# A down projection in fp32r parts inside the gate/up loop of a one-layer decoder trunk

**Trace summary.** The page is one execution under the profiler, slowest core; times in us unless marked ns, Lnnn a source line. Parts: engine busy times, 40 slices in busy tenths (PEclk is TensorE's granted clock), DMA queues, the critical chain, the costliest instruction groups (busy, mean ns, idle before and its releaser), DMA issues.

```text
span 283.6 us, 5629 instructions; the slowest of 8 cores (281.8 to 283.6 us)
## 1 busy us (share of the span) xinstructions
PE 271.7 (96%) x2127; PEld 259.9 (92%) x2127; DVE 103.2 (36%) x227; ACT 64.6 (23%) x129; POOL 39.5 (14%) x44
## 2 busy tenths in 40 slices
PE   7699999999999999999999999999999999999980
PEld 7599999999999889999999999999999999999980
DVE  1266647573463474055641142222222221000003
ACT  4466424322123120003124330000000002101010
POOL 2353036430000053004112000000000000001000
PEclk9999999999999999999999999999999999999996
DMA  6996213292402009999999999999999999930002
GB/s 148 294 334 212 77 39 109 59 283 105 146 4 76 0 16 236 243 349 320 357 328 319 53 82 307 318 339 330 338 346 315 297 331 340 329 143 2 0 0 75
DMA packets 18386, 56.70 MB, mean 200 GB/s; under 512 B 3380, under 2 KB 3896, under 8 KB 18360
## 3 DMA queue, kind: packets, MB, share of 16 engines
q1 hardware_dynamic: 17920, 55.29, 65.6%
q10 hardware_dynamic: 440, 1.06, 1.9%
HBM read 55.22 MB, written 1.12 MB: 199 GB/s over the span
## 4 chain that ended last, share of the span: by engine, by line
PE 92%; DMA 3%; DVE 1%; ACT 1%; SPq 0%; issue 0%; DVEq 0%; ACTq 0%
PE ps L1098 36%; PE ps L1179 31%; PE ps L1385 14%; PE ps L1328 5%; DMA ring<-w_kv 3%; PE ps L1259 2%; DVE kv_lo L743 0%; ACT kv_hi L586 0%; PE ps L1107 0%; PE ps L1186 0%; DVE rstd L1085 0%; PE ps L1317 0%; PE ps L1286 0%; PE ps L1278 0%; PE ps L1266 0%
## 5 line engine op out<-in xcount | busy, mean ns | idle before, releaser
L1179 PE MATMUL ps<-kv_hi,xh_mov 128*128 128x512 f32 x336 | 62.8, 322 | 2.3 <-ACT xh_mov L598 1.4
L1179 PEld LDWEIGHTS ps<-kv_hi,xh_mov 128*128 128x128 f32 x336 | 51.7, 188 | 7.7 <-issue 2.9
L1098 PE MATMUL ps<-xn,more 128*128 128x129 f32 x446 | 50.6, 274 | 0.0
L1098 PEld LDWEIGHTS ps<-xn,more 128*128 128x128 f32 x446 | 50.2, 191 | 0.0
L1179 PE MATMUL ps<-kv_lo,xh_mov 128*128 128x512 f32 x168 | 35.5, 320 | 0.2 <-DVE kv_lo L743 0.2
L1179 PEld LDWEIGHTS ps<-kv_lo,xh_mov 128*128 128x128 f32 x168 | 27.7, 188 | 2.9 <-issue 0.4
L1098 PE MATMUL ps<-xn,ring 128*128 128x129 f32 x256 | 28.9, 274 | 0.0
L1098 PEld LDWEIGHTS ps<-xn,ring 128*128 128x128 f32 x256 | 28.7, 191 | 0.0
L1385 PE MATMUL ps<-hid,more 128*128 128x129 f32 x236 | 26.7, 274 | 0.0
L1385 PEld LDWEIGHTS ps<-hid,more 128*128 128x128 f32 x236 | 26.5, 191 | 0.0
L1074 DVE TENSOR_TENSOR gu<-ps,rstd 128x258 f32<-128x258 f32 x22 | 9.4, 426 | 43.7 <-PE ps L1098 43.5
(11 more groups left out here) (225 smaller groups left out, 251.9 us busy)
## 6 DMA issues: line engine op xcount, KB each, us to landing
more<-w_gu SPq DMA_DIRECT2D x28, 512.0 KB, 19.1
ring<-w_gu SPq DMA_DIRECT2D x16, 512.0 KB, 19.5
more<-w_down SPq DMA_DIRECT2D x11, 512.0 KB, 18.6
ring<-w_quo SPq DMA_DIRECT2D x8, 512.0 KB, 5.6
more<-w_out SPq DMA_DIRECT2D x8, 512.0 KB, 15.8
ring<-w_kv SPq DMA_DIRECT2D x7, 516.0 KB, 11.4
xh_raw<-x_hist SPq DMA_DIRECT2D x5, 512.0 KB, 3.8
ring<-w_down SPq DMA_DIRECT2D x5, 512.0 KB, 19.2
```

What stands on the lines that cost most here:

```text
L1098: ins = pe.matmul(out, w[:, i, :], mov(k), start=begin and i == 0, stop=end and i == len(ks) - 1)
L1179: ins = pe.matmul(out, tokens(j, x, k), c(w[:, k]), start=first and head, stop=last and w is kv_lo)
```

**Old kernel.**

| what | value |
| --- | --- |
| time, median of 3 runs | 285.09 us (284.36 to 323.64) |
| time of the profiled execution | 285.12 us, span 283.6 us |
| TensorE matmul busy | 271.7 us (96% of the span) |
| VectorE / ScalarE / GpSimd busy | 103.2 / 64.6 / 39.5 us |
| moved by DMA | 56.70 MB, 200 GB/s on average |
| chain that ended last | TensorE 92%: gate/up and input 36%, history 31%, down 14% |
| 160 to 236 us (gate/up) | TensorE 76.00 us busy, VectorE 22.53, ScalarE 9.49, DMA share 1.02, 290 GB/s |
| 20 to 70 us (history) | TensorE 50.00 us busy, VectorE 29.02, ScalarE 19.45, DMA share 0.41, 134 GB/s |

**Task.**

```python
D_MODEL = 1024; D_FF = 2816; CHUNK = 128
def rmsnorm(x, g):
    xf = x.astype(jnp.float32)
    r = xf * lax.rsqrt(jnp.mean(xf * xf, axis=-1, keepdims=True) + EPS)
    return (r * g.astype(jnp.float32)).astype(x.dtype)
...
    hn = rmsnorm(x, g_mix)
    proj = jnp.einsum('btd,dc->btc', hn, w_in).astype(jnp.float32)
    ...   # mLSTM heads and multi-scale pooling give mix
    x = x + jnp.einsum('btc,cd->btd', mix, w_out).astype(x.dtype)
    h2 = rmsnorm(x, g_ffn)
    a = jnp.einsum('btd,df->btf', h2, w_gate)
    bu = jnp.einsum('btd,df->btf', h2, w_up)
    x = x + jnp.einsum('btf,fd->btd', jax.nn.silu(a) * bu, w_down).astype(x.dtype)
    return x, ...
y_prompt = rmsnorm(xp, g_final)      # and y_sample likewise
```

**Change tried.** The down projection moves into the gate/up loop. Its weights are laid out as 22 chunks [128 channels of f, 1024]; the hidden tile of 128 tokens is held and the weights move, 2 x 512 columns, accumulating over f in two PSUM banks as [token, channel]. Hidden tile and weights are each split into an fp32r high part (ScalarE) and a low part (VectorE), and three of the four products are taken. The residual enters through eight matmuls with the identity. The sample token's down projection is a running product on VectorE, summed over partitions by eight one-column matmuls. The last norm is by rows, with the squares summed by ScalarE's accumulator. From f = 3 on gate and up read a normalised input, and the separate normalisation of their result is dropped. History norms come from a second, row-major load of the history tokens (7 x 512 KB), squared and summed by ScalarE; the VectorE and TensorE sums for them are gone. The slots fall from 24 to 22.

```diff
-J_DOWN = J_GU + 2 * FT
-DOWN_PARTS = ((0, 8), (8, 16), (16, FT))
-NCH = J_DOWN + len(DOWN_PARTS) * KT
+FFN_CHUNKS = 3
+NCH = J_GU + FFN_CHUNKS * FT
-NMORE = (4, 7, 5)
+NMORE = (4, 3, 5)
...
+            def load_rows(j):
+
+                if j == 1:
+                    sp.wait_ge(*at("own_ssq"))
+                elif j:
+                    sp.wait_ge(row_ssq, j if j == HT - 1 else j - 1)
+                sp.dma_start(x_rows[ROWS_IN[j]], x_rows_d[j]).then_inc(rows_at[ROWS_IN[j]], 16)
...
-            def hist_square(j):
...
-                act.activation(sq_h, xh_raw[:, j % 3], ACT.Square).then_inc(xh_sq, 1)
+            def row_squares(j):
+
+                act.wait_ge(rows_at[ROWS_IN[j]], 16 * ROWS_IN[:j + 1].count(ROWS_IN[j]))
+                act.activation(x_rows[ROWS_IN[j]], x_rows[ROWS_IN[j]], ACT.Square, accum_out=hist_ssq[:, j:j + 1]).then_inc(row_ssq, 1)
...
+            def wd_high_part(f):
+
+                act.wait_ge(*chunk_in(j_down(f)))
+                if f >= 3:
+                    act.wait_ge(down_done, f - 2)
+                act.activation(wd_hi[:, f % 3, :], raw_chunk(j_down(f)), ACT.Copy).then_inc(wd_high, 1)
+
+            wd_high_part(0)
+            wd_high_part(1)
...
             for f in range(FT):
...
+                    act.wait_ge(gate_done, f + 1)
+                    act.activation(sig[:, f % 2, :], ps[:, GU_BANK[f % 3], 0:N], ACT.Sigmoid).then_inc(sig_done, 1)
+                act.wait_ge(hid_done, f + 1)
+                if f >= 3:
+                    act.wait_ge(down_done, f - 2)
+                act.activation(hid_hi[:, f % 3, :], hid[:, f % 3, CHUNK], ACT.Copy).then_inc(hid_high, 1)
+                if f + 2 < FT:
+                    wd_high_part(f + 2)
...
+            for i in range(2):
+                act.wait_ge(half_done, i + 1)
+                act.activation(xn2n[:].rearrange("p k t -> p (k t)")[:, i * W:(i + 1) * W], ps[:, Y_BANK + i, :], ACT.Square,
+                               accum_out=y_part[:, i:i + 1]).then_inc(ev["y_squared"], 1)
...
-            def hist_sum(j):
...
-                dve.tensor_reduce(hist_ssq[:, j % 2, :], sq_h.rearrange("p k t -> p t k"), AX.X, ALU.add).then_inc(xh_ssq, 1)
...
+            def wd_low_part(f):
+
+                dve.wait_ge(wd_high, f + 1)
+                if f >= 3:
+                    dve.wait_ge(down_done, f - 2)
+                dve.tensor_tensor(wd_lo[:, f % 3, :], raw_chunk(j_down(f)), wd_hi[:, f % 3, :].bitcast(F32), ALU.subtract)\
+                   .then_inc(wd_split, 1)
+
+            def sample_part(f):
...
+                    ins = dve.scalar_tensor_tensor(out=acc_s[:], in0=raw_chunk(j_down(f)), scalar=h_s, in1=acc_s[:],
+                                                   op0=ALU.mult, op1=ALU.add)
+                ins.then_inc(s_prod, 1)
...
+                else:
+                    dve.wait_ge(sig_done, f + 1)
+                    dve.tensor_tensor(prod[:, s, :], ps[:, b, 0:N], sig[:, s, :], ALU.mult).then_inc(gu_prod, 1)
...
+                    dve.tensor_tensor(hid[:, f % 3, :], ps[:, b + 1, 0:N], prod[:, s, :], ALU.mult).then_inc(hid_done, 1)
+                if f == 0:
+                    dve.tensor_tensor(xn2n[:], xn2[:], across(rstd2[:], KT), ALU.mult).then_inc(ev["x_normed"], 1)
...
+                dve.tensor_tensor(hid_lo[:, f % 3, :], hid[:, f % 3, CHUNK], hid_hi[:, f % 3, :].bitcast(F32), ALU.subtract)\
+                   .then_inc(hid_split, 1)
+                sample_part(f)
+                if f + 2 < FT:
+                    wd_low_part(f + 2)
...
-            def sum_squares(j):
...
+            def down(f):
+
+                pe.wait_ge(hid_split, f + 1)
+                pe.wait_ge(wd_split, f + 1)
...
+                terms = ((hid_hi, wd_hi), (hid_hi, wd_lo), (hid_lo, wd_hi))
...
+                for (h, w), i in order:
+                    first, last = f == 0 and (h, w) == terms[0], f == FT - 1 and (h, w) == terms[-1]
+                    ins = pe.matmul(ps[:, Y_BANK + i, :], h[:, f % 3, :], w[:, f % 3, i * W:(i + 1) * W], start=first, stop=last)
...
+            def residual():
+
+                for n in range(KT):
+                    pe.matmul(ps[:, Y_BANK + n // H, n % H * P:(n % H + 1) * P], own(n)[:, CHUNK], ident, start=False, stop=False)
+
+            def sample_sums(ns):
+
+                for n in ns:
+                    ins = pe.matmul(ps[:, S_BANK, n:n + 1], acc_s[:, n * P:(n + 1) * P], ones[:, 0:1], start=True, stop=True)
+                return ins
...
-            for n in range(KT):
-                for part, (a, b) in enumerate(DOWN_PARTS):
...
-                        ins = pe.matmul(out, w[:, f - a, :], hid[:, f, :], start=f == 0, stop=f == FT - 1)
...
+                if f == DOWN_FIRST:
+                    down(0)
+                if f >= DOWN_FIRST and f < FT - 1:
+                    down(f - 1)
+            residual()
+            down(FT - 2)
...
+            sample_sums(range(0, S_BEFORE))
+            down(FT - 1)
+            sample_sums(range(S_BEFORE, KT)).then_inc(ev["s_reduced"], 1)
```

More of the change, by code:

```diff
@@ L106 @@
     "pe_decode": "s_den s_num h_turned s_ssq",
-    "pe_norms": "ffn_ssq y_ssq",
+    "pe_norms": "ffn_ssq s_reduced s_y_ssq",
 }
@@ L121, in trunk_program @@
     x_hist_d = inp("x_hist", [HT, P, KT, P])
+    x_rows_d = inp("x_rows", [HT, P, D])
     vecs_d = inp("vecs", [P, NVEC])
@@ L129, in trunk_program @@
     w_gu_d = inp("w_gu", [2 * FT, P, KT, P])
-    w_down_d = inp("w_down", [KT, P, FT, P])
+    w_down_d = inp("w_down", [FT, P, D])
+    g_row_d = inp("g_row", [P, D])
     C_d = inp("state_C", [P, H, P])
-    y_d = outp("y", [P, KT, N])
+    y_d = outp("y", [P, D])
+    y_s_d = outp("y_s", [P, KT])
     C_end_d = outp("C_end", [P, H, P + 1])
@@ L195, in trunk_program @@
     small = place("small", [P, 8, H])
-    hist_ssq = place("hist_ssq", [P, 2, P])
+    y_part = place("y_part", [P, 5])
+    s_part = place("s_part", [P, 3])
+    s_out = place("s_out", [P, 3, KT])
+    hist_ssq = place("hist_ssq", [P, HT])
     s_row = place("s_row", [H, 8])
@@ L243, in trunk_program @@
     at[0] = own_at
-    hid_f = place("hid_f", [P, 2, N])
+    wd_hi = place("wd_hi", [P, 3, D], F32R)
+    wd_lo = place("wd_lo", [P, 3, D], F32R)
+    hid_hi = place("hid_hi", [P, 3, P], F32R)
+    hid_lo = place("hid_lo", [P, 3, P], F32R)
+    hid = place("hid", [P, 3, N])
+    prod = place("prod", [P, 2, N])
     sig = place("sig", [P, 2, N])
-    hid = place("hid", [P, FT, N])
     more.append(place("more_1", [P, NMORE[1], KT * P]))
@@ L252, in trunk_program @@
     x_total = place("x_total", [P, N])
-    y_total = place("y_total", [P, N])
     root = place("root", [P, 1])
-    y_g = place("y_g", [P, KT, N])
-    y_out = place("y_out", [P, KT, N])
+    xn2n = place("xn2n", [P, KT, N])
     more.append(place("more_2", [P, NMORE[2], KT * P]))
@@ L301, in trunk_program @@
         rows_out, rows_in = sem("rows_written"), sem("rows_in")
-        xh_hi, xh_lo, xh_sq, xh_ssq, xh_sum = (sem(n) for n in ("xh_hi", "xh_lo", "xh_sq", "xh_ssq", "xh_sum"))
+        xh_hi, xh_lo, row_ssq = (sem(n) for n in ("xh_hi", "xh_lo", "row_ssq"))
+        rows_at = [sem(f"row_in{i}") for i in range(2)]
         w_hi, w_lo = sem("w_hi"), sem("w_lo")
@@ L307, in trunk_program @@
             "unit_done", "s_added", "unit_evac", "o_evac", "pool_evac"))
-        out_done, resid, x_gained, x_sq, x_added, y_added = (sem(n) for n in (
-            "out_done", "resid", "x_gained", "x_sq", "x_added", "y_added"))
+        out_done, resid, x_gained, x_sq, x_added = (sem(n) for n in (
+            "out_done", "resid", "x_gained", "x_sq", "x_added"))
         gate_done, gu_done, gu_norm, sig_done, gu_prod, hid_done = (sem(n) for n in (
             "gate_done", "gu_done", "gu_norm", "sig_done", "gu_prod", "hid_done"))
-        down_part, down_done, x_final, y_sq, y_gained, y_ready = (sem(n) for n in (
-            "down_part", "down_done", "x_final", "y_sq", "y_gained", "y_ready"))
+        hid_high, hid_split, wd_high, wd_split, s_prod, down_done, half_done = (sem(n) for n in (
+            "hid_high", "hid_split", "wd_high", "wd_split", "s_prod", "down_done", "half_done"))
+        g_tok_in = sem("g_tok_in")
         def chunk_used(j):
@@ L324, in chunk_used @@
                 return out_done, j - J_OUT + 1
[L325 to L331, removed]
+            f, part = divmod(j - J_GU, FFN_CHUNKS)
+            return (gate_done, gu_done, s_prod)[part], f + 1
         def chunk_dims(j):
@@ L373, in hist_vg, with j_down @@
             return ps[:, b + 1:b + 3, 0:VG]
+        def j_down(f):
+            return J_GU + FFN_CHUNKS * f + 2
         def weights(j):
@@ L401, in trunk_program @@
         TOTAL_COL = 64
-        SSQ_COL = 2 * N
-        DOWN_BANK = (7, 0, 2, 3, 4, 5, 1, 7)
+        Y_BANK = 6
+        S_BANK, S_SSQ_BANK = 2, 3
+        RAW_FROM = 3
+        DOWN_FIRST = 2
+        S_BEFORE = 4
         block = ctx.enter_context(nc.Block())
@@ L429, in source @@
```

(154 more changed lines are left out.)

83 lines of the change are left out of this document (28 added, 55 removed).

**Effect.** The kernel now needs 1.5% less time.

The changed kernel takes 280.39 us (median of 6 runs, 279.75 to 281.8), against 284.49 us for the kernel before beside it: a ratio of 0.9852, interval [0.9826, 0.9877]. That is 1.5% faster, where 275 us was forecast. One run of the kernel before, of 323.64 us, was in a slower state and is left out of the ratio. (Two corrections to what is said ahead of the prediction: the slots fall from 24 to 20, since 8 + 4 + 3 + 5 are 20, and not to 22; and the lowest rate of the kernel before from 170 to 241 us is 297 GB/s, and the rate falls to near zero only behind 255 us.)

The account below looks back on a forecast made before the run. TensorE was taken to bound the kernel where the change acts. Terms of -10 (down), +1.8 (residual), +1.6 (sums), -1.4 (history) and -2 (closing chain) summed to -10, so 275 us, range 270.5 to 280.5.

Parts of the forecast that it names:

- The step that failed: Gate/up and down loop: per f, VectorE's 3.2 us and ScalarE's 1.7 fit under TensorE's 5.0; latency hidden, down one f late.
- The price of a down step: Down projection: 352 fp32 passes, 39.8 us, become 132 fp32r matmuls at 0.225 to 0.235 us, about 30 us; gain 10 us.
- The added matmuls: New on TensorE: eight residual matmuls, 0.226 us each, 1.8 us, and eight one-column sums, about 1.6 us.
- The end: Closing chain, 9 us from the last down matmul: the 0.97 us reciprocal becomes a single column's; about 2 us less.
- The history part: History phase: seven small sums of squares leave TensorE, about 1.4 us back.
- the prediction's terms for it: Gate/up and down stretch: -10 us for the down projection, +1.8 for residual matmuls, +1.6 for one-column sums.
- The rival named in the prediction: Gate/up and down loop: weights wanted at 315 GB/s; at 290, 119 us not 109, ending at 285; no separate chance given.

**Why the prediction was wrong.**

**The main cause of the measured outcome.** The change removes about 9 us of work and chain from the end of the kernel, but TensorE stalls where the down steps begin. The down steps of the first two hidden tiles, f = 0 and f = 1, stand back to back behind gate/up of f = 2, while VectorE delivers the two low parts of the hidden tile 3.8 us apart and one step takes 1.5 us. TensorE waits 2.1 us ahead of the second step on seven cores. Two cores, the slowest among them, wait 2.1 and 1.4 us ahead of the first step too, behind a late start of ScalarE whose cause is open. On three cores, with the slowest again, TensorE then runs 1.5 to 1.6 us longer at the lower clock; a fourth had the lower clock inside the wait and lost nothing more by it. With the down steps each one or more f later, and the same matmuls otherwise, the kernel took 276.62 us where the changed one took 280.39 us: 3.8 us of a possible gain of 8 went into this one place.

**The step that failed.** The prediction held that VectorE (3.2 us per f) and ScalarE (1.7 us) fit under TensorE's 5.0 us and that the down step comes one f late, so that their latency is hidden; it put the waits of TensorE in the loop at nothing. In the steady loop this is true: from 180 to 262 us TensorE is busy for 82.00 of 82 us. It says nothing of the first two steps, where the schedule puts two down steps into one f, and where VectorE still has the 1.23 us normalisation of the input ahead of the first low part, and a sample product and a weight's low part of 0.75 and 1.22 us before it even starts on the second tile. A budget of rates was used where an order of arrival was needed. With only the second down step and those after it moved one f later (one behind again from f = 12 on), the kernel took 276.70 us. The gain of 4.1 us is under half of the 10 us that were forecast. That 280.39 us still lies inside the stated range, by 0.1 us, is luck: the range had no term for a wait of TensorE or for its clock.

**The clock.** A fall of the granted clock was no term of the prediction. With nine matmuls, whose result is not used, in the place of the 2.1 us wait, so that the second down step started just as late, the granted clock stayed at 1.00 on all cores from 166 to 184 us and the time was 279.27 us instead of 280.39. The profile of that kernel has no wait ahead of the first down step either, so these 1.1 us are the clock and that first wait together, and their shares are not shown. The other 2.6 us of the 3.8 came back when the second step moved; the traces show 2.2 us of it, 3.69 us from one step to the next less the 1.47 that a step takes. The Trainium skill, "TensorE: Matmul & The Clock Gate", Part 1, says that the array's clock is gated by how busy the engine has been recently. The trace of the slowest core agrees, with 0.51 of the full clock from 174 to 176 us behind the stretch from 168 to 172 us in which TensorE was busy for 1.88 of 4 us; core 6 was busy for 1.94 us of the same 4 and kept 1.00.

**The price of a down step** was the right mechanism, a little mis-sized. Taken over were 22 old steps at 39.4 us in all (235.3 to 274.7 us). A new f takes 4.96 us and a gate/up pair alone took 3.57 us before (182.09 to 185.66 us between two tiles), so a down step adds 1.39 us, 0.23 us for each of its six matmuls of 512 columns, or 30.6 us in all: 8.8 us saved where 10 were planned. The Trainium skill, "FP8 and Floating Point Precision", TensorE Precision Notes, says that true fp32 takes four passes through the array. If each of the three products taken here in fp32r is one pass, three quarters of the old 39.4 us give an estimate of 29.6 us by that rule. The trace comes near it with 30.6.

**The added matmuls** came as priced: the eight with the identity 1.7 us (1.8 forecast), the eight one-column sums 0.8 us before the last down step and 0.95 behind it (1.6 forecast).

**The end** shrank by 2.9 us with the second half of the sums inside it, from 8.86 to 5.92; 2 were forecast without them. The reciprocal of 0.97 us is now 0.16.

**The history part** was mis-sized in what it brings to the time: 1.4 us were forecast. Alone in the kernel before, it made the median core 1.5 us earlier at the own chunk's keys in the profile, but over all executions the median core ended 0.8 us earlier, the slowest 0.4 us, and the time went from 284.5 to 284.13 us, a ratio of 0.9992 [0.9971, 1.0013]. The slowest core sets the time. In the profiled execution it had waited 2.5 us for its first weights and run at 0.57 of the clock from 8 to 12 us; whether that holds for the other executions is not shown.

**The sum closes on the profiled executions.** With the waits gone, the slowest core's gate/up and down stretch runs from 156.7 to 269.1 us, 112.4 us against 118.4 (156.35 to 274.74) before, where the prediction's terms for it (-10 + 1.8 + 1.6) gave -6.6; the end is 6.0 against 8.9. That is -6.0 and -2.9; everything ahead of the stretch ends 0.4 us later. Together -8.5, from a span of 283.6 to 275.1 us. The forecast of 275 us needed 1.4 us from the history part as well.

**The rival named in the prediction,** that the weight stream at 290 GB/s would bound the loop, did not come: TensorE waited for no chunk in the loop on any core, and the slices of the changed kernel from 167 to 251 us show 315 to 379 GB/s.

**What to carry to other kernels.**

When a stage is moved into a loop, price its steady state by rates, but walk its first two or three steps in order of time: what must be ready for the first use, in which order the helping engines get there, and what else was put in front of it. A short wait of TensorE can cost more than itself, so where buffers allow, start such a stage a step later and catch up afterwards. A gain that most cores show in an early stage is no gain in time until the slowest core shows it too.

**What the runs showed of the hardware.**

The lower clock was granted behind a single wait of about 2.1 us on some cores and not on others: core 0 of the changed kernel waited 2.08 us, ran the next gate/up in 4.91 instead of 3.49 us (171.77 to 176.68) and had a granted clock of 0.50 from 172 to 174 us, while core 6 waited 2.06 us at the same place and kept 1.00. The lower level cost 1.6 us on core 0 (1.42 + 0.19) and on core 5 (1.05 + 0.57) and 1.5 us on core 1. On core 4 it cost nothing, because it fell into a step behind which TensorE had to wait anyway: that step took 2.79 instead of 1.47 us, and the wait behind it was 0.89 us instead of 2.1.

TensorE changes between fp32 matmuls of 129 columns and fp32r ones of 512 in the same loop at no price that can be seen: 4.96 us per f are 3.57 of gate/up and 1.39 of down, no more than six matmuls at the pace of the history phase of the kernel before, where 1032 columns took 0.47 us, or 0.23 us for 512.
